# Projections with a 512-wide moving operand, and partial sums joined by VectorE between the steps of its search

### What is the reference?

```python
def peer_ffn(x, w_q, sub_keys, u, v):
    def block(xb):
        q = (xb @ w_q).reshape(PEER_TOKEN_BLOCK, PEER_HEADS, 2, PEER_HALF)
        s = jnp.einsum('thcd,hckd->thck', q, sub_keys).astype(jnp.float32)
        s1, i1 = lax.top_k(s[:, :, 0], PEER_TOPK)
        s2, i2 = lax.top_k(s[:, :, 1], PEER_TOPK)
        cand_s = (s1[..., :, None] + s2[..., None, :]).reshape(PEER_TOKEN_BLOCK, PEER_HEADS, PEER_TOPK * PEER_TOPK)
        ...
        top_s, pos = lax.top_k(cand_s, PEER_TOPK)
        eidx = jnp.take_along_axis(cand_i, pos, axis=-1)
        gate = jax.nn.softmax(top_s, axis=-1).astype(xb.dtype)
        h = jax.nn.gelu(jnp.einsum('thkd,td->thk', u[eidx], xb), approximate=False)
        return jnp.einsum('thk,thkd->td', gate * h, v[eidx])
```

### Which lines change?

From the fourth query slab (`MERGED` = 3) to `u` slab 63, in both layers, a slab is 16 matmuls of `w_hi` against hi and lo of the activations side by side (512 columns, into a bank of a pair), and 16 of `w_lo` against hi (256 columns, into the first halves of the pair's banks). A slab now fills a pair of banks, and there are two pairs. ScalarE copies the second halves to SBUF (`copy_part`), VectorE adds them to the first (`sum_parts`), and the gelu or the query columns follow from that sum. While VectorE searches, the sums stand in its program at places set by a count of assumed microseconds (`keep_up`, `due`). The scores are spread between the merged slabs, in the order `SCORES`, and the search is cut to follow them. From slab 23 on `hot2` is four fused instructions for a group in place of three wide ones, and every third `hot1` goes from ScalarE to VectorE. In the first block the rotary angles and tables, some row loads and the rests of `R_v` come at other places.

```diff
+MERGED = 3
+TOPPED = 19
+SCORES = [(0, 0), (0, 1), (1, 0), (1, 1), (0, 2), (1, 2), (0, 3), (1, 3)]
-        hT_hi = sb("hT_hi", [P, DC, T], f32r)
-        hT_lo = sb("hT_lo", [P, DC, T], f32r)
+        hT_both = sb("hT_both", [P, DC, 2, T], f32r)
+        hT_hi, hT_lo = hT_both[:, :, 0, :], hT_both[:, :, 1, :]
-        G = [ctx.enter_context(nc.psum_tensor(f"G{i}", [P, 512], f32)) for i in range(4)]
+        GG = [ctx.enter_context(nc.psum_tensor(f"GG{i}", [P, 2, 512], f32)) for i in range(2)]
+        G = [GG[i // 2][:, i % 2, :] for i in range(4)]
+            def project_merged(l, m):
+                s0, pair = SLAB0[f"pq{l}"] + MERGED, m % 2
+                s = s0 + m
...
+                    pe.wait_ge(*pair_taken(l, m))
+                for half in range(2):
+                    q = half_ready(s, 0, half)
+                    parts = [(4 * half + i, a, slice(i * 256 + a * P, i * 256 + (a + 1) * P)) for i in range(4) for a in range(2)]
+                    for c, a, w in parts:
+                        nc.tensor.matmul(GG[pair][:, a, :], w_hi[:, q, w], hT_both[:, c, :, :].rearrange("p s t -> p (s t)"),
+                                         start=c == 0, stop=False, skip_group_check=True)
+                    for c, a, w in parts:
+                        last = nc.tensor.matmul(GG[pair][:, a, 0:T], w_lo[:, q, w], hT_hi[:, c, :], start=False,
+                                                stop=c == DC - 1, skip_group_check=True)
+                    last.then_inc(half_done, 1)
@@ TensorE, experts
-                for n in range(2, 7):
-                    project_slab(SLAB0[f"pq{l}"] + n, 0, hT, DC, False)
+                project_slab(SLAB0[f"pq{l}"] + 2, 0, hT, DC, False)
+                project_merged(l, 0)
...
+                project_merged(l, 1)
...
+                for i in range(4):
+                    scores(i)
+                for m in (2, 3):
+                    project_merged(l, m)
+                for i in range(4, 6):
+                    scores(i)
+                project_merged(l, 4)
+                for n in range(GATED - 1):
+                    project_merged(l, QUERIES + n)
+                    if n == 0:
+                        for i in range(6, 8):
+                            scores(i)
@@ ScalarE, experts
+                def gelu(n):
+                    m = QUERIES + n
+                    copy_part(m)
+                    split_half(SLAB0[f"u{l}"] + n + RING, 1)
+                    act.wait_ge(sem(f"summed{l}"), m + 1)
+                    nc.scalar.activation(big[:, at(n, 512)].rearrange("p (a t) -> p a t", a=2), parts_of(m)[0], ACT.Gelu
+                                         ).then_inc(pair_taken(l, m)[0], 1)
@@ VectorE, experts
+                def sum_parts(m):
+                    first = parts_of(m)[0]
+                    to = first if m >= QUERIES else K_q[:, 2 * (MERGED + m):2 * (MERGED + m) + 2, :]
+                    dve.wait_ge(sem(f"part_copied{l}"), m + 1)
+                    V.tensor_tensor(to, first, addend[:, :, :], ALU.add).then_inc(sem(f"summed{l}"), 1)
...
+                def due(m):
+                    return 8.0 + 5.55 * (m - 2) + 1.7 * ((m >= 4) + (m >= 6))
+                def keep_up(us):
+                    passed[0] += us
+                    while passed[0] >= due(summed[0]) and summed[0] <= QUERIES + TOPPED:
+                        sum_parts(summed[0])
+                        passed[0] += 0.8
+                        summed[0] += 1
...
+                top_scores(0, (0, 1))
+                top_scores(1, (2, 3))
+                top_scores(0, (4,))
...
-                    chosen = X[(w0 + 3) % 4][:, :].rearrange("p (q j) -> p q j", q=4)
-                    link(V.tensor_tensor(chosen, bc(counting, 1, 4), bc(picksT[:, 1, t], 2, NKEYS), ALU.is_equal))
-                    V.tensor_tensor(hot[:, 3 + x % 2, :, :], chosen, bc(gate16[:, 0, t], 2, NKEYS), ALU.mult)
-                    V.tensor_tensor(hot[:, 5 + x % 2, :, :], chosen, bc(gate16[:, 1, t], 2, NKEYS), ALU.mult
-                                    ).then_inc(sem(f"hot2_{l}"), 1)
+                    for q in range(4):
+                        t = 4 * x + q
+                        last = V.scalar_tensor_tensor(hot[:, 3 + x % 2:7:2, q, :], bc(counting, 1, 2), picksT[:, 1, t:t + 1],
+                                                      bc(gate16[:, :, t], 2, NKEYS), ALU.is_equal, ALU.mult)
+                    last.then_inc(sem(f"hot2_{l}"), 1)
...
                 for n in range(GATED, GATED + SPAN):
-                    times_gelu(n)
-                    for x in groups_of(n):
+                    sum_parts(QUERIES + n)
+                    for i, x in enumerate(groups_of(n)):
                         times_gates(x)
                         if x + 2 < GROUPS:
                             hot2(x + 2)
+                        hot1(x + 3)
+                        if i == 0:
+                            times_gelu(n)
```

More of the change, by code:

```diff
@@ L109, in gives_tile @@
 def gives_tile(name, n):
+    if name in ("u0", "u1") or name in ("pq0", "pq1") and n >= MERGED:
+        return False
     return name not in ("v0", "v1", "m_q", "m_kv0", "m_kv1") and (name not in ("a_out", "r_out") or n < 4)
@@ L180, in build @@
         ident = sb("ident", [P, P])
-        ident_r = sb("ident_r", [P, P], f32r)
+        addend_at = here()
+        addend = sb("addend", [P, 2, T])
+        ident_r = twin("ident_r", [P, P], f32r, addend_at)
         iota = sb("iota", [P, P])
@@ L311, in build, with parts_of, pair_taken, hot1_count @@
         picks = picksT[:, :, :].rearrange("p a t -> p (a t)").rearrange("p (b a k) -> p b a k", b=NB, a=3)
+        def parts_of(m):
+            pair = GG[m % 2]
+            return pair[:, :, 0:T], pair[:, :, T:2 * T]
+        def pair_taken(l, m):
+            return sem(f"pair_taken{l}_{m % 2}"), m // 2
+        QUERIES = SLABS["pq0"] - MERGED
+        assert all((SLAB0[f"pq{l}"] + MERGED) % 4 == 0 for l in range(2))
+        def hot1_count(x):
+            return x // 3 + 1 if x % 3 == 2 else x // 3 * 2 + x % 3 + 1
         def gate_bank(l, g):
@@ L581, in lead_rows @@
                                   transposed=transpose_second if b == 0 and s > SLAB0[stage] else None)
+            def project_merged(l, m):
+                s0, pair = SLAB0[f"pq{l}"] + MERGED, m % 2
+                s = s0 + m
+                if m < 2:
+                    for i in range(2):
+                        pe.wait_ge(g_free[2 * pair + i], tiles_before(s0 + 2 * pair + i))
+                else:
+                    pe.wait_ge(*pair_taken(l, m))
[9 more added lines that the diff above has]
+                    last.then_inc(half_done, 1)
             def project(stage, src, k, rows, count=None):
@@ L834, in experts, with scores @@
                           lambda i: x_read(pe, f"p_tr{l}", i))
-                for n in range(2, 7):
-                    project_slab(SLAB0[f"pq{l}"] + n, 0, hT, DC, False)
+                def scores(i):
+                    b, part = SCORES[i]
+                    if part == 1:
+                        s = SLAB0[f"pq{l}"] + 2
+                        pe.wait_ge(g_free[s % 4], tiles_before(s) + 1)
+                    if part:
+                        pe.wait_ge(sem(f"summed{l}"), 2 * part + 1 - MERGED + 1)
+                    tile = x_begin(f"p_s{l}", i)
+                    for a in range(4):
+                        hc = 4 * part + a
+                        last = nc.tensor.matmul(tile[:, a * P:(a + 1) * P], K_q[:, hc, b * P:(b + 1) * P],
+                                                keysT[:, hc, :], start=True, stop=True)
+                    last.then_inc(x_full, 1)
+                project_slab(SLAB0[f"pq{l}"] + 2, 0, hT, DC, False)
+                project_merged(l, 0)
                 pe.wait_ge(sem(f"queries{l}"), 2)
@@ L1291, in norm_rows, with tables_and_rows @@
                 row(A_lnb, "ln_b")
+            def tables_and_rows():
+                norm_rows()
+                rotary_tables()
             def rates_and_rows():
-                norm_rows()
+                other_rows()
                 decay_logs()
@@ L1410, in experts, with take_query_columns, take_scores, copy_part @@
                 split_half(SLAB0[f"pq{l}"] + RING, 1)
-                for n in range(7):
+                def take_query_columns():
+                    for i in range(2):
+                        tile, free = x_tile(act, f"p_qt{l}", i)
+                        nc.scalar.activation(flat(K_q[:, 2 * i:2 * i + 2, :]), tile[:, :], ACT.Copy).then_inc(free, 1)
+                def take_scores(tiles):
+                    for i in tiles:
+                        b, part = SCORES[i]
+                        tile, free = x_tile(act, f"p_s{l}", i)
+                        nc.scalar.activation(flat(K_s[:, b, 4 * part:4 * part + 4, :]), tile[:, :], ACT.Copy
+                                             ).then_inc(free, 1)
+                def copy_part(m):
```

(167 more changed lines are left out.)

45 lines of the change are left out of this document (16 added, 29 removed).

### What does the profiler show before the change?

How to read it: one execution, slowest core, us unless ns; L and a number is a source line. 1 busy time by engine, 2 the same in 40 slices (tenths; PEclk the granted TensorE clock), 3 DMA queues, 4 the chain that set the end, 5 groups by cost and what they waited for, 6 DMA issues and landing times.

```text
span 2246.1 us, 42878 instructions
## 1 busy us (share of the span) xinstructions
PE 2219.6 (99%) x15104; PEld 2037.3 (91%) x15104; DVE 1490.1 (66%) x2876; ACT 1231.0 (55%) x1925; POOL 1123.1 (50%) x494
## 2 busy tenths in 40 slices
PE   8999999999999999999999999999999999999998
PEld 6997988999999999998888889899999999888886
DVE  5432763433697777777777764459877777777777
ACT  4545644444547888853333346445688886333332
POOL 6878449588688777740000025668877775000000
PEclk9999999999999999999999999999999999999999
DMA  6645436356455455465556654545554455556654
GB/s 206 241 160 179 160 113 200 131 185 216 144 185 183 162 162 162 159 211 192 193 193 210 195 175 136 172 155 178 183 167 162 159 166 200 195 192 192 212 192 129
DMA packets 109645, 399.05 MB, mean 178 GB/s; under 512 B 12752, under 2 KB 13136, under 8 KB 108752
## 3 DMA queue, kind: packets, MB, share of 16 engines
q1 hardware_dynamic: 104688, 380.16, 51.7%
q10 hardware_dynamic: 4832, 17.17, 2.3%
HBM read 394.13 MB, written 3.15 MB: 177 GB/s over the span
## 4 chain that ended last, share of the span: by engine, by line
PE 95%; DVE 2%; issue 1%; POOL 1%; ACT 1%; DMA 0%; ACTq 0%; DVEq 0%; POOLq 0%; SPq 0%
PE G L446 18%; PE G L448 18%; PE G L447 18%; PE XX L448 11%; PE XX L446 11%; PE XX L447 11%; PE XX L876 1%; PE XX L878 1%; PE G L513 1%; POOL w_lo L2299 1%; PE G L506 1%; PE G L500 1%; PE XX L855 1%; PE XX L787 0%; DMA ring<-slabs_in 0%
## 5 line engine op out<-in xcount | busy, mean ns | idle before, releaser
L2299 POOL TENSOR_TENSOR w_lo<-ring,w_hi 128x1024 fp32r<-128x1024 f32 (+1 forms) x468 | 1115.1, 2406 | 770.3 <-ACT w_hi L1093 769.7
L1093 ACT ACTIVATE w_hi<-ring 128x1024 fp32r<-128x1024 f32 x722 | 745.5, 1056 | 592.7 <-PE XX L448 408.5
L446 PE MATMUL G<-hT_hi,w_hi 128*128 128x256 f32 x2816 | 806.1, 286 | 0.8 <-POOL w_lo L2299 0.8
L447 PE MATMUL G<-hT_lo,w_hi 128*128 128x256 f32 x2816 | 796.3, 283 | 0.0
L448 PE MATMUL G<-hT_hi,w_lo 128*128 128x256 f32 x2816 | 796.2, 283 | 0.0
L446 PEld LDWEIGHTS G<-hT_hi,w_hi 128*128 128x128 f32 x2816 | 539.6, 192 | 1.6 <-POOL w_lo L2299 1.0
L447 PEld LDWEIGHTS G<-hT_lo,w_hi 128*128 128x128 f32 x2816 | 539.8, 192 | 0.3
L448 PEld LDWEIGHTS G<-hT_hi,w_lo 128*128 128x128 f32 x2816 | 539.5, 192 | 0.0
L446 PE MATMUL XX<-w_hi,hT_hi 128*128 128x512 f32 x1024 | 398.5, 389 | 0.0
L448 PE MATMUL XX<-w_hi,hT_lo 128*128 128x512 f32 x1024 | 398.4, 389 | 0.0
L447 PE MATMUL XX<-w_lo,hT_hi 128*128 128x512 f32 x1024 | 398.4, 389 | 0.0
(11 more groups left out here) (320 smaller groups left out, 2511.6 us busy)
## 6 DMA issues: line engine op xcount, KB each, us to landing
ring<-slabs_in SPq DMA_DIRECT2D x722, 512.0 KB, 4.6
big<-rows_in ACTq DMA_DIRECT2D x10, 512.0 KB, 6.3
big<-rows_in ACTq DMA_DIRECT2D x3, 1024.0 KB, 8.1
big<-keys_in ACTq DMA_DIRECT2D x2, 1024.0 KB, 7.2
h_kept<-h ACTq DMA_DIRECT2D x2, 1024.0 KB, 10.0
h<-h_kept ACTq DMA_DIRECT2D x2, 1024.0 KB, 7.6
big<-ws_in ACTq DMA_DIRECT2D x1, 1024.0 KB, 8.3
out<-h SPq DMA_DIRECT2D x4, 256.0 KB, 2.0
```

The lines of the kernel that those rows point to most:

```text
L446: nc.tensor.matmul(out, a_hi, b_hi, start=start, stop=False, skip_group_check=True)
L447: nc.tensor.matmul(out, a_hi, b_lo, start=False, stop=False, skip_group_check=True)
L1093: nc.scalar.activation(w_hi[:, 2 * j + half, 0:n], ring[j][:, half * 1024:half * 1024 + n], ACT.Copy).then_inc(hi_ready, 1)
L2299: Q.tensor_tensor(w_lo[:, 2 * j + half, 0:n], ring[j][:, half * 1024:half * 1024 + n], w_hi[:, 2 * j + half, 0:n], ALU.subtract).then_inc( ...
```

### How fast was the old version?

| | |
|---|---|
| time, median of 3 (lowest to highest) | 2248.08 us (2246.6 to 2248.54) |
| the profiled execution's own time | 2247.95 us |
| its span in the profile | 2246.1 us |
| TensorE busy | 2219.6 us, 99% of the span |
| VectorE, ScalarE, GpSimd busy | 1490.1, 1231.0, 1123.1 us |
| share of TensorE in the chain that ended last | 95% |
| granted TensorE clock | 0.998 of full speed |

### Faster or slower?

The edit hardly moved the run time (-0.39%).

The kernel took 2238.36 us (median of 5 runs, 2236.71 to 2241.06) against 2246.65 us before (5 runs): 8.3 us less, a ratio of 0.9961 with a 95% interval of 0.9948 to 0.9973. That is faster, but about two fifths of the forecast gain, and just outside the range.

The account below looks back on a forecast made before the run. TensorE was taken to bound the kernel where the change acts, its matmuls following without a gap. 2248 - 26 (merged slabs) - 2 (first block) + 6 (hand-over waits) = 2226 us, range 2216 to 2238 us.

Parts of the forecast that it names:

- TensorE bounds the kernel, and a merged slab is 0.19 us shorter: Merged slabs, both layers: each goes from 5.73 to 5.54 us on TensorE, 26 us less over 138 slabs.
- The hand-over costs 6 us: Pairs of banks copied, added and read by the gelu: 3 us of waiting in each layer, 6 us in all.
- In the search it depends on where the sums stand; the wait will be for the picks: Search, up to the transposes: slack of the picks falls from 4.7 to about 1 us, less what sums wait for slabs.
- From slab 23 on the hand-over fits: From slab 23 on: copy, sum and the gelu's read were expected to fit within one slab of 5.5 us.
- The first block gives back some 2 us: First block: its edits may give back some 2 us of small waits.
- The strongest way to slower, 1 us of waiting at each of 27 slabs, 2276 us: Slabs up to the gates, both layers: late sums add 54 us, about 2276 us; slower by over 0.2%, chance 0.06.

### Why was the prediction wrong?

The forecast was 2226 us, 2216 to 2238 us: 26 us off for a shorter matmul stream, 2 us off in the first block, 6 us back for waits at the hand-over of the banks, where ScalarE copies the second halves of a slab's result, VectorE adds them to the first, and ScalarE's gelu then frees the pair of banks. Measured were 2238.36 us, 8.3 us below the 2246.65 us of before. **The main cause: the hand-over cost 21.1 us and not 6, which is nearly all of the 23.5 us that the merged slabs save on TensorE, and what was measured is the gain of the first block's edits.** The first block's edits alone took the kernel before from 2246.86 to 2238.83 us, the rest of the change alone to 2246.09 us. That the kernel got faster, as forecast, is luck: the merged slabs, from which the gain was to come, brought nothing that can be told from noise. With the terms as they were found the sum comes out: 2246.7 - 23.5 - 8.0 + 21.1 + 1.5 = 2237.8 us; the 1.5 us, read from the profile, are those of the last paragraph here.

- *TensorE bounds the kernel, and a merged slab is 0.19 us shorter.* Right but for the size: slabs went from 5.76 to 5.59 us wherever nothing waits, 0.17 us, or 23.5 us over 138 slabs. (The prediction's 48 x 0.119 us is 5.71 us and not 5.73, so that its own figures give 0.18 us and 24 us.) The Trainium skill's page "TensorE: Matmul & The Clock Gate", section "Back-to-back issue gap", gives for isolated matmuls a spacing of the columns at 2.4 GHz plus 2.5 ns; by that, an estimate, matmuls of 256 and 512 columns stand 0.109 and 0.216 us apart, and 16 matmuls fewer would save 0.04 us a slab. The trace differs, with 0.12 us for 256 columns and 0.23 us for 512, and it decides.
- *The hand-over costs 6 us.* This is the step that failed. With the copies and sums of the `u` slabs left out, the kernel took 2217.28 us, 21.1 us less than with them, and no merged slab waited for anything. By the distances between slabs it is 9.1 us in each layer from the fourth query slab to the last `u` slab (428.92 us against 419.78 us), and 1.5 us more at the start of `v`. The sizes, 0.59 us for a copy and 0.70 us for a sum, were as forecast; it is the waiting that was mis-sized.
- *In the search it depends on where the sums stand; the wait will be for the picks.* Half right. The picks, the search's result, came 0.9 us before TensorE needed them. But the sums of three `u` slabs (1 to 3) ran 3.2 to 4.7 us behind their copies because steps of the search stood ahead of them in VectorE's program, and that of slab 20 stood behind the picks' last step and a memset of 1.76 us. The prediction summed VectorE's load over the search and did not ask for each slab whether its pair was free within 5.6 us. Moving only these four sums of each layer gave 2229.0 us, 9.4 us less, so that this part of the 21.1 us is shown to be sums that stand too late. The Trainium skill's page "TensorE: Matmul & The Clock Gate", section "Architectural detail: the array is 16× 32×32, not 1× 128×128", says that VectorE and ScalarE are strictly first in, first out; the trace agrees, with a sum whose copy ended at 599.00 us and which ran at 603.71 us, right behind the search's step.
- *From slab 23 on the hand-over fits.* Wrong. About 3.9 us a layer were lost there: 1.7 us at slab 23, 0.63 us at each of three slabs (33, 44 and 55), and small change. Two single waits in the changed kernel's timeline, on the `w_lo` for slab 24 and on the one-hot table for a gate matmul:

```profile
716.18 0.47 PE L622 MATMUL GG<-hT_both,w_hi 128*128 128x512 f32 x1 [1.49 <-POOL w_lo L2475]
...
780.62 0.22 PE L936 MATMUL XX<-hot 128*128 128x128 f16 x1 [0.47 <-DVE hot L2281]
```

  With no copies and sums in the `u` slabs both kinds of wait vanish, so they are second-hand. That ScalarE's rounding and VectorE's tables come later because of them is argued, not shown. Copy and sum were not tried apart, nor was the new way in which the change builds the one-hot tables on VectorE.
- *The first block gives back some 2 us.* Too small by 6 us: alone its edits brought 8.0 us. The list of TensorE's waits before had this at its head, and the prediction passed over it:

```profile
PE G L446 <- issue: 5.7, 1, 5.7
```

  Behind it was VectorE: its copy of a finished bank stood behind the rotary angles, TensorE stood still from 36.03 to 41.69 us, and then it ran at half its clock.
- *The strongest way to slower, 1 us of waiting at each of 27 slabs, 2276 us.* Its mechanism, sums that come late, is the one behind at least 9.4 us of the loss, but not at every slab: four of them waited in the search of each layer, 0.4 to 2.0 us each by the distances between slabs, and in the others the sums kept step with TensorE. (With 26 us and 2 us off and 54 us back it would be 2274 us.)

About 1.5 us more were lost between the layers in the changed kernel's profile: from the last matmul of the first layer's `v` to the start of the second layer's fourth query slab it is 124.16 us, against 122.67 us before. The change also moves three small steps of VectorE in the attention there. TensorE waits 2.56 us in one piece for one of them, `M_oTl`, where it waited 0.69 and 1.81 us before, and a stretch at half clock follows. With the four sums moved the steps and the wait are the same, the clock stays full, and it is 122.45 us: so the loss goes with the clock and not with the wait itself.

### What carries over to other kernels?

An engine that works in order has no slack to lend: when a short link of another engine's chain is put into its program, ask for every single one what stands ahead of it and by when the buffer must be free, not whether the sum of the work fits. With two buffers of 5.6 us each, a link that came 4.7 us late stopped TensorE for 1.6 us, and moving four such links in each layer was worth 9.4 us, more than the 8.3 us of the whole change. A wait listed under "issue" with no releaser deserves the same question: here, by the timeline, it was a bank that another engine had not yet emptied, and the edits that took it away were worth 8 us.

### What did the runs show of the hardware?

A wait of TensorE costs more than its length when the clock falls with it. Before, TensorE ran no matmul from 36.03 to 41.69 us, and when it went on the granted clock was half, 1.2 GHz, until about 47.1 us; over both the kernel lost 8.5 us to the changed one. Shorter waits had it both ways. In the changed kernel's profile 2.56 us of waiting in the second layer's attention were followed by a stretch at half clock (timeline, then the stretch with PEclk third from the right):

```profile
1394.28 0.71 PE L718 MATMUL XX<-ident,big 128*128 128x128 f32 x4 [2.56 <-DVE M_oTl L2437]
```

```profile
1394.70:1398.00 3.30, 3.30 (x10) 2.67 (x9) 1.53 (x2) 0.60 (x1) 1.12 (x1) 0.50 0.67 216
```

In the run with the four sums moved the same wait, 2.56 us for the same tile, was followed by a full clock (PEclk 1.00 from 1386 to 1390 us). In the first block of the changed kernel's profile 2.06 us of waiting for GpSimd's `w_lo` were followed by half clock too: 18 matmuls from 73.8 to 77.1 us (PEclk 0.50), where the kernel before ran 30 at full clock. With the copies and sums left out the same wait was 1.48 us, and the clock stayed full.
